# Expert blocks of two mixture-of-experts layers divided in quarters instead of halves, with a ring of 14 weight pieces

### Which function is being tuned?

```python
def swiglu(h, wg, wu, wd):
    return (jax.nn.silu(h @ wg) * (h @ wu)) @ wd

def grouped_experts(hs, idx, wts, w_eg, w_eu, w_ed):
    ...
    counts = jnp.bincount(flat_e, length=N_EXPERTS)
    ...
    ys = lax.map(run_block, (xs, block_e)).reshape(n_blocks * EXPERT_BLOCK, d)
    contrib = ys[dest] * wts.reshape(n_assign)[order][:, None]
    return jnp.zeros((n_tok, d), ys.dtype).at[tok].add(contrib)

def moe_ffn(h, w_router, b_router, w_eg, w_eu, w_ed, w_sg, w_su, w_sd):
    idx, wts = route(h, w_router, b_router)
    routed = lax.map(lambda a: grouped_experts(a[0], a[1], a[2], w_eg, w_eu, w_ed), (h, idx, wts))
    return routed + swiglu(h, w_sg, w_su, w_sd)
```

### What was edited?

A block is now divided in quarters of 32 rows. In layer 0 the first four ranks have 128 slots, in layer 1 they have 96. The other ranks have 160, 128, 96, 64 or 32, and groups of them fill whole blocks. If any part of a block is 32 rows wide, all of the block is issued in parts of 32. That makes 44 blocks in layer 0 (13 whole, 16 in halves, 15 in quarters) and 29 in layer 1 (11 in halves, 18 in quarters). The ring has 14 pieces. To make room in SBUF several tiles share memory, and the gate rows are loaded at the end of the expert stage.

```diff
+ROOM = 3 * NSLOT + 2
...
-FIXED_PIECES = 3 * FIXED - 1
-CLASSES = ((3, 27), (0, 8))
+CLASSES = ((4, (((5, 1, 2), 3), ((4, 2, 2), 6), ((3, 3, 2), 9), ((3, 1), 1), ((3, 3, 3, 3), 1))),
+           (3, (((3, 1), 8), ((2, 2), 10), ((2, 1, 1), 8))))
+Q = 32
...
     def __init__(self, l):
...
+        fixed, groups = CLASSES[l]
+        turns = sorted((x / times, g) for g, (group, times) in enumerate(groups) for x in range(times))
+        order = [q for x, g in turns for q in groups[g][0]]
+        many = [fixed] * FIXED + sorted(order, reverse=True)
+        of = {q: [r for r in range(FIXED, NE) if many[r] == q] for q in set(order)}
+        ranks = list(range(FIXED)) + [of[q].pop(0) for q in order]
+        self.cap = [Q * q for q in many]
...
+        for r in ranks:
+            self.where[r], end = at, at + self.cap[r]
+            self.quarters += [(r, x) for x in range(0, self.cap[r], Q)]
+            while at < end:
+                slots = next(n for n in (P, P // 2, Q) if at % n == 0 and at + n <= end)
+                self.blocks[at // P].append((r, at % P, slots, at - self.where[r]))
+                self.ends[r] = at // P
+                at += slots
         for b, parts in enumerate(self.blocks):
...
+            if any(slots == Q for r, at, slots, first in parts):
+                self.blocks[b] = [(r, at + x, Q, first + x) for r, at, slots, first in parts for x in range(0, slots, Q)]
...
+        more = e.sb(st, f"more_weights{l}", [P, (ROOM - 3 * NSLOT) * PIECE])
+        order = [(slots[(first + 1) % RING], 3), (slots[2], 3), (more, ROOM - 3 * NSLOT), (slots[first % RING], 3), (slots[3], 3)]
+        r.room = [tile[:, x * PIECE:(x + 1) * PIECE] for tile, n in order for x in range(n)]
...
-            b.ac = e.sb(st2, f"act{l}", [P, 2, DE])
+            b.ac = b.sl
...
-        load_gate_rows(sp, a, l, 5, r.rows, s_rows)
-
-        pieces(0, 6)
+        pieces(0, ROOM - 6)
         for i, t in enumerate(tiles):
             sp.wait_ge(s_hta, i + 1)
             sp.dma_start(a["h_rows"][t * P:t * P + P, :], ht[:, i % 2]).then_inc(s_hs[i % 2], 16)
         sp.wait_ge(s_dn, nt)
-        pieces(6, 9)
+        pieces(ROOM - 6, plan.prefetched)
...
+            sp.wait_ge(s_oc, 1)
+            load_gate_rows(sp, a, l, 5, r.rows, s_rows)
+            sp.wait_ge(s_rows, 32)
...
-                    act.wait_ge(s_ac, n - 1)
+                    act.wait_ge(s_h, n - 1)
...
-                if n >= 2:
-                    dve.wait_ge(s_h, n - 1)
```

More of the change, by code:

```diff
@@ L78 @@
 FIXED = 4
-FIXED_PIECES = 3 * FIXED - 1
-CLASSES = ((3, 27), (0, 8))
+CLASSES = ((4, (((5, 1, 2), 3), ((4, 2, 2), 6), ((3, 3, 2), 9), ((3, 1), 1), ((3, 3, 3, 3), 1))),
+           (3, (((3, 1), 8), ((2, 2), 10), ((2, 1, 1), 8))))
+Q = 32
 NOVER = 4
-ROWBLKS = 52
-MAXBLK = 56
+ROWBLKS = MAXBLK = 44
 NOTOKEN, NOROW = 1024.0, 16384.0
-M_IOTA, M_TOK, M_PIDX, M_PIDX1, M_OVER = 0, 128, 132, 133, 134
-M_KROW, M_KCOL, M_RANK, M_OFF = 646, 710, 711, 711 + 2 * MAXBLK
-M_BASE, M_CAP, M_ROW = M_OFF + 2 * MAXBLK, M_OFF + 2 * MAXBLK + 1, M_OFF + 2 * MAXBLK + 2
+M_IOTA, M_TOK, M_PIDX, M_PIDX1 = 0, 128, 132, 133
+M_KROW, M_KCOL, M_RANK, M_OFF = 134, 198, 199, 199 + 4 * MAXBLK
+M_BASE, M_CAP, M_ROW = M_OFF + 4 * MAXBLK, M_OFF + 4 * MAXBLK + 1, M_OFF + 4 * MAXBLK + 2
 NMOE = M_ROW + MAXBLK
@@ L96, in __init__ @@
     def __init__(self, l):
[L97 to L112, removed]
-        for b, parts in enumerate(self.blocks):
[L114 to L118, removed]
+        fixed, groups = CLASSES[l]
[5 more added lines that the diff above has]
+        self.cap = [Q * q for q in many]
+        self.where, self.ends = [0] * NE, {}
+        self.blocks = [[] for b in range(sum(many) * Q // P)]
+        self.quarters = []
+        at = 0
+        for r in ranks:
[6 more added lines that the diff above has]
+                at += slots
+        for b, parts in enumerate(self.blocks):
+            if any(slots == Q for r, at, slots, first in parts):
+                self.blocks[b] = [(r, at + x, Q, first + x) for r, at, slots, first in parts for x in range(0, slots, Q)]
         self.pieces = self.new_pieces(0, (0, 1))
@@ L124, in __init__ @@
         self.at = {x: i for i, x in enumerate(self.pieces)}
+        self.prefetched = next(i for i, x in enumerate(self.pieces) if x[0] >= FIXED)
     def new_pieces(self, b, cs):
         return [(r, c) for c in cs for r, at, slots, first in self.blocks[b] if first == 0]
[L129 to L135, removed]
 ALU = mybir.AluOpType
@@ L200, in build @@
         s_rows_set = kept_sem("y_rows_set")
-        pieces = [kept_sem(f"expert_weights{i}") for i in range(3 * NSLOT)]
+        pieces = [kept_sem(f"expert_weights{i}") for i in range(ROOM)]
         chain = [0, 0]
@@ L1540, in moe @@
         r.yidx = e.sb(st, f"slot_row{l}", [P, nb], I32)
-        r.order = e.sb(st, f"expert_order{l}", [1, 2 * nb], I32)
+        r.order = e.sb(st, f"expert_order{l}", [1, 4 * nb], I32)
         r.over = e.sb(st, f"overflow_table{l}", [1, 3, P], I32)
@@ L1547, in moe @@
         first = PLACE[l, "shared", 0]
-        order = [(first + 1) % RING, 2, first % RING, 3]
-        r.room = [slots[q][:, x * PIECE:(x + 1) * PIECE] for q in order for x in range(3)]
+        more = e.sb(st, f"more_weights{l}", [P, (ROOM - 3 * NSLOT) * PIECE])
+        order = [(slots[(first + 1) % RING], 3), (slots[2], 3), (more, ROOM - 3 * NSLOT), (slots[first % RING], 3), (slots[3], 3)]
+        r.room = [tile[:, x * PIECE:(x + 1) * PIECE] for tile, n in order for x in range(n)]
         with ExitStack() as st2, nc.Block() as block:
@@ L1575, in shared_route_stage @@
     nb = len(plan.blocks)
-    C2 = 2 * nb
+    NQ = 4 * nb
     EC = 4
@@ L1579, in shared_route_stage @@
     con = r.con
-    last_slot = slots[NSLOT - 1]
+    last_slot = slots[3]
     at = [0]
@@ L1596, in shared_route_stage @@
     acT = carve(2 * DE, 2, 2, P)
-    logits = last_slot[0:NE, at[0]:at[0] + nt * P]
+    logits = carve(nt * P)[0:NE]
     s_con, s_wr, s_rt, s_ht, s_hta, s_g, s_sl, s_ac, s_h, s_at, s_dn, s_ya = (sem(f"{x}{l}") for x in (
@@ L1601, in shared_route_stage @@
     s_hs = [sem(f"h_rows_written{i}_{l}") for i in range(2)]
-    s_rows, s_lg, s_S = sem(f"moe_rows_loaded{l}"), sem(f"logits_stored{l}"), sem(f"scores_ready{l}")
+    s_lg, s_S = sem(f"logits_stored{l}"), sem(f"scores_ready{l}")
     e.freed[n] = (s_dn, nt)
@@ L1617, in shared_route_stage, with quarter_ps @@
     less = e.sb(st, f"expert_less{l}", [P, NE])
-    perm = e.sb(st, f"half_of_expert{l}", [P, C2])
+    perm = e.sb(st, f"quarter_of_expert{l}", [P, NQ])
     permT = e.sb(st, f"expert_of_rank{l}", [P, NE])
-    tables = e.sb(st, f"rank_tables{l}", [P, 2, P])
+    tables = carve(2 * P, 2, P)
     posT = e.sb(st, f"positionT{l}", [P, nt * P])
-    posh = e.sb(st, f"half_position{l}", [P, nt, C2])
+    posh = carve(nt * NQ, nt, NQ)
     empty = e.sb(st, f"slot_empty{l}", [P, nb])
-    one = e.sb(st, f"slot_onehot{l}", [P, 2, nt, 2 * EC, 64], FP16)
-    s_m, s_pos, s_posr, s_tp, s_pT, s_less, s_rk, s_perm, s_pmt, s_ph, s_phv, s_ord, s_ordv, s_one, s_tok, s_pl = (
+    one = r.rows[:].bitcast(FP16).rearrange("p v d -> p (v d)").rearrange("p (c x) -> p c x", c=2)
+    one = one[:, :, 0:nt * 4 * EC * Q].rearrange("p c (t q s) -> p c t q s", t=nt, q=4 * EC)
+    s_m, s_pos, s_posr, s_tp, s_pT, s_less, s_rk, s_perm, s_pmt, s_ph, s_phv, s_one, s_tok, s_pl = (
         sem(f"{x}{l}") for x in (
             "masks_ready", "ranks_in_expert_done", "positions_ready", "positions_transposed", "positionsT_stored",
-            "experts_compared", "expert_ranks_done", "halves_ready", "ranks_ready", "half_positions_done", "half_positions_stored", "order_done",
-            "order_stored", "onehot_ready", "tokens_done", "places_done"))
+            "experts_compared", "expert_ranks_done", "quarters_ready", "ranks_ready", "quarter_positions_done", "quarter_positions_stored",
+            "onehot_ready", "tokens_done", "places_done"))
     rank_ps, count_ps = PS[:, 7, 4 * NE:4 * NE + nt * NE], PS[:, 7, 0:NE]
     tok_ps, ccol_ps = PS[:, 7, NE:NE + nb], PS[0:NE, 7, 2 * NE:2 * NE + 1]
-    rkrow_ps, order_ps, place_ps = PS[:, 2, 0:NE], PS[0:1, 2, 2 * NE:2 * NE + C2], PS[:, 7, 2 * NE:4 * NE]
+    rkrow_ps, order_ps, place_ps = PS[:, 2, 0:NE], PS[0:1, 2, NE:NE + NQ], PS[:, 7, 2 * NE:4 * NE]
     def pair_bank(i):
         return 6 if i < 2 else 3
+    def quarter_ps(i):
+        bank, at = ((6, 256), (3, 256), (3, 0), (2, 256))[i]
+        return PS[:, bank, at:at + NQ]
     @block.sync
@@ L1654, in _ @@
         sp.wait_ge(s_dn, nt)
-        pieces(6, 9)
+        pieces(ROOM - 6, plan.prefetched)
         for i in range(2):
             sp.wait_ge(s_hs[i], 16 * (nt // 2))
-        sp.wait_ge(s_S, 1)
-        pieces(9, FIXED_PIECES)
-        sp.wait_ge(s_rows, 32)
     @block.vector
@@ L1716, in _ @@
         e.vlink(V.reduce_sum(kcol[0:NE, 1:2], less[0:NE], AX))
```

(55 more changed lines are left out.)

### What does the profiler show before the change?

The page is one execution under the profiler, slowest core; times in us unless marked ns, Lnnn a source line. Parts: engine busy times, 40 slices in busy tenths (PEclk is TensorE's granted clock), DMA queues, the critical chain, the costliest instruction groups (busy, mean ns, idle before and its releaser), DMA issues. The chain is left out here.

```text
span 2922.0 us, 29728 instructions
## 1 busy us (share of the span) xinstructions
PE 2393.8 (82%) x10534; PEld 1470.0 (50%) x10534; DVE 1043.6 (36%) x2048; ACT 618.2 (21%) x1241; POOL 244.8 (8%) x238
## 2 busy tenths in 40 slices
PE   5998886599997799999999349976697698887881
PEld 3886544478874344444444148854586343333330
DVE  3412555753334342111111373246764331111114
ACT  2322241132222111111111032223243111110100
POOL 0000000000000111111111310000000011111112
PEclk7999887799998799999999669966799899999995
DMA  5213462027623377999999542210143699999984
GB/s 226 87 49 118 168 259 87 16 98 303 246 87 126 133 255 300 421 419 409 402 392 374 192 172 79 87 44 1 44 166 122 247 343 420 419 418 412 410 357 143
DMA packets 108165, 660.93 MB, mean 226 GB/s; under 512 B 22448, under 2 KB 22448, under 8 KB 51056
## 3 DMA queue, kind: packets, MB, share of 16 engines
q1 hardware_dynamic: 75184, 583.45, 50.5%
q0 software_dynamic: 32832, 75.56, 7.0%
HBM read 624.28 MB, written 78.68 MB: 241 GB/s over the span
## 5 line engine op out<-in xcount | busy, mean ns | idle before, releaser
L2007 PE MATMUL banks<-weights,gatheredT 128*64 128x512 f32 (+1 forms) x2096 | 648.6, 600 | 60.2 <-DMA weights<-in_wexp 60.0
L2007 PEld LDWEIGHTS banks<-weights,gatheredT 128*64 128x64 f32 (+1 forms) x2096 | 247.9, 158 | 451.4 <-issue 451.4
L2030 PE MATMUL banks<-weights,actT 128*64 128x512 f32 (+1 forms) x1048 | 329.6, 603 | 26.7 <-DMA weights<-in_wexp 25.4
L2104 DVE COPY actT<-banks 128x256 f32<-128x256 f32 x90 | 38.2, 425 | 642.7 <-PE banks L2017 642.7
L335 PE MATMUL banks<-weights_r,hT_high 128*128 128x512 f32 (+1 forms) x592 | 229.6, 388 | 0.0
L2030 PEld LDWEIGHTS banks<-weights,actT 128*64 128x64 f32 (+1 forms) x1048 | 118.6, 158 | 174.5 <-issue 170.0
L2064 ACT ACTIVATE silu<-banks 128x256 f32<-128x256 f32 x90 | 34.6, 384 | 649.6 <-PE banks L2007 649.6
L1981 POOL DMA_INDIRECT y_rows<-hT,slot_row x90 | 91.1, 1012 | 953.2 <-DVE hT L2111 918.9
L2111 DVE COPY hT<-banks 128x512 f32<-128x512 f32 x90 | 62.3, 692 | 257.3 <-PE banks L2030 257.1
L1915 POOL TENSOR_TENSOR weights<-weights 128x256 f32<-128x256 f32 x6 | 10.4, 1729 | 1580.5 <-ACT weights L1883 1580.5
L333 PE MATMUL banks<-hT_high,weights_high_in 128*128 128x512 f32 (+1 forms) x336 | 127.8, 380 | 14.3 <-DVE weights_r L362 14.3
(11 more groups left out here) (403 smaller groups left out, 3506.6 us busy)
## 6 DMA issues: line engine op xcount, KB each, us to landing
weights<-in_wexp SPq DMA_DIRECT2D x384, 1024.0 KB, 27.2
weights<-in_wseq SPq DMA_DIRECT2D x44, 2048.0 KB
weights<-in_wseq SPq DMA_DIRECT2D x14, 3072.0 KB
y_rows<-constants SPq DMA_DIRECT2D x4, 6656.0 KB, 27.5
h_rows<-weights SPq DMA_DIRECT2D x6, 512.0 KB, 3.7
weights<-in_wseq SPq DMA_DIRECT2D x2, 1088.0 KB
x_resident<-in_x SPq DMA_DIRECT2D x1, 2048.0 KB, 18.5
cv<-mod_rows SPq DMA_DIRECT2D x4, 512.0 KB, 7.6
```

Of the source, the lines that this page charges most:

```text
L2007: last = T.matmul(PS[at:at + many, 2 + p, :], b.xT[:, p, 4 * c + k, at:at + many], weights(rank, c, k), start=c == k == 0, stop=c == 1 and ...
L2030: last = T.matmul(PS[at:at + many, 4 + j, :], b.acT[:, p, k, at:at + many], weights(rank, 2, 2 * k + j), start=k == 0, stop=k == 1)
L2104: V.tensor_copy(b.acT[:, p].rearrange("p k t -> p (k t)"), PS[:, 6, 0:2 * P]).then_inc(s_at, 1)
```

### How long did it take before?

| what | value |
|---|---|
| median of 3 runs | 2923.99 us |
| the profiled execution's own time | 2923.88 us |
| its span | 2922.0 us |
| TensorE busy (matmul) | 2393.8 us, 82% |
| TensorE weight loads | 1470.0 us, 50% |
| VectorE busy | 1043.6 us, 36% |
| ScalarE busy | 618.2 us, 21% |
| expert weights moved | 384 transfers of 1024 KB |
| gate-up products of the experts (2,096 instructions) | 648.6 us |
| down products of the experts (1,048 instructions) | 329.6 us |

### What did the forecast say?

It took TensorE, with the DMA nearly as full, to bound layer 0's expert stage and weight transfers layer 1's. Gains of 38 us in layer 0, 8 in layer 1 and 2 in routing took 2924 to 2876 us, range 2850 to 2906.

### Did it help?

Change in run time: -2.4%.

The changed kernel took 2853.38 us (median of 4 runs, 2846.93 to 2860.63) against 2922.68 us (2921.16 to 2926.04) in the runs of before that it was compared with: a ratio of 0.9756, 95% interval 0.9737 to 0.9776, or 69 us less. Its profiled execution has a span of 2853.9 us against 2922.0.

A forecast was written before the change was run, and what follows sets the result against it.

The forecast's parts named there:

- Four parts of 32 columns run side by side: Expert stages: four 32-column parts were expected to run side by side on TensorE, as two parts in halves do.
- a slower kernel: If only two parts of 32 run side by side: quartered block 24 us, kernel near 3050 us; chance of slower 0.11.
- Weight loads bound a block in quarters, at likely 13 us and at most 14.6: Quartered blocks: 64 loads at 0.137 us, 8.8 us against 7.1, set the block's time; a whole block takes 12.1 us.
- TensorE's work falls by 83 us and the transfers become the bound in layer 0: Layer 0's expert stage: TensorE's work falls from 637 to 554 us, so the stage turns to the DMA's bound.
- The size of that gain, 38 us: Layer 0's expert stage: 38 us counted of at most 65, for queues part idle at both ends and waits of quartered blocks.
- 65 us were called the most to be had: Layer 0, 1060 to 1640 us: 209 MB at 406 GB/s need 515 us instead of 580.
- Layer 1 gains little, as it was at the transfers' bound already: Layer 1's expert stage: only about 8 us, by two more pieces of room and denser blocks at its start.
- 2 us from fewer blocks in the routing: Routing: fewer blocks were to give 2 us.

### Why was the prediction right, and which of its terms were off?

The main cause of the measured outcome is the plan of the blocks. With all of the change but the plan (the 52 and 38 blocks of before put back) the kernel stands at 0.9982 of the kernel before, and with the plan but a ring of 12 pieces at 0.9791; with both it stands at 0.9756. The plan asks for more experts' weights per unit of TensorE's time: the eight blocks behind the first four bring 13 new experts instead of seven. That brings the stage of layer 0 from TensorE's bound to the bound of the weight transfers, from its first blocks on: 610.5 to 558.6 us between the first and the last gate-up product.

- **Four parts of 32 columns run side by side: right.** This was the step on which a slower kernel hung. An instruction of 32 columns costs TensorE 0.119 us, about a fourth of a whole one's 0.449 us.
- **Weight loads bound a block in quarters, at likely 13 us and at most 14.6: wrong.** The loads were counted one after another, 64 at up to 0.137 us. They overlap as the products do: four loads of 32 columns take 0.13 us together, and then no load runs for 0.30 us. The block costs 12.3 us or less. The stage ends at the transfers' bound either way, so this miss hardly shows in the time.
- **TensorE's work falls by 83 us and the transfers become the bound in layer 0: right.** Its busy time within the stage fell from 598 to 516 us. With a quarter of the gate-up products left out on top of the change, the stage fell by only 7.7 us more.
- **The size of that gain, 38 us: too small, it is 52 us.** This term of the sum was mis-sized in two ways. First, 65 us were called the most to be had, from 209 MB between 1060 and 1640 us at 406 GB/s, the mean of a stretch of the kernel before. That mean hides a rate that falls from 420 to 390 GB/s at a full DMA share; after the change the queues move 416 GB/s from 1150 to 1540 us. At 420 GB/s the 209 MB would need 498 us, so by this estimate up to 82 us were to be had. Second, 27 of the 65 us were taken off, mainly for queues that stay partly idle at the start and the end of the stage. But the start is where much of the gain came from: in the first 140 us of the stage the queues move 344 GB/s after the change and 254 before, 12.6 MB more, or 30 us at 420 GB/s.
- **Why it comes out so: the two bounds follow each other in the old plan.** With a quarter of the gate-up products left out of the kernel before, TensorE's busy time in layer 0's stage fell by 70 us, but the stage by 21 us only. When the experts of two blocks each were then moved away from its start, it fell by another 16.5 us. The two more pieces of the ring are worth 5 us. These make 43 of the 52 us; they come from single profiles of different kernels and need not add up exactly. The remaining 9 us were not isolated. A candidate is the hole that the experts of two blocks make in the middle after their move: six slices of 15 us at 302 to 390 GB/s are 6.7 MB short of 420 GB/s, some 16 us by this estimate. The empty slots, of which the new plan has 1,024 fewer in layer 0, are hardly a part of it: 5,632 more of them in the scatters went with a stage only 2.6 us longer.
- **Layer 1 gains little, as it was at the transfers' bound already: right in kind, but mis-sized, 18.2 instead of 8 us.** The ring gives 5.0 us of it. Leaving out a quarter of the gate-up products in the kernel before gave 6.5 us: a stage at the transfers' bound on average still had TensorE's bound at its start (60 of 60 us busy at 286 GB/s). The rest, some 7 us, looks like that of layer 0 by the rates (309 against 286 GB/s at the start, 415 against 408 later), but no run isolated it.
- **2 us from fewer blocks in the routing: not seen.** Outside the expert stages the stretches changed by +2.4, -3.0 and +2.6 us, 2 us more in sum, which is less than single executions of one kernel differ (2846.93 to 2860.63 us for the changed kernel).

So the gain was 69 us where 48 were forecast. Both large terms were too small, and the range of 2850 to 2906 us holds the time of 2853.38 us with 3 us to spare.

### What carries over to other kernels?

Where a stage streams weights through a ring and its mean shows both TensorE and the queues full, cut it at its start: 140 us with TensorE always busy and the queues at 254 GB/s, then a long stretch of full queues, was here two bounds one after the other, and the bytes that the queues didn't move early set the end. Packing more streams of weights into each block of products, and asking for many of them early, then can give more than the cut of products alone: here 47 us in layer 0 with the ring of 12 pieces, against 21 us. When you estimate the most to be had, look at the rate of the transfers slice by slice and not only at the mean of the stretch that is to be improved.

### What did the runs show of the hardware that was not expected?

- Slots that an indirect scatter skips cost almost nothing: with 9,344 more of them, and 10,512 more small packets, the two stages were 2.6 and 1.9 us longer. But the page's count of HBM bytes written went from 65.57 to 103.84 MB, while the queue's own bytes stayed (75.54 and 75.58 MB). The difference of 38.27 MB is 73 x 128 rows of 4 KB, so that line counts the skipped rows in full.
- The queues' rate at a full share isn't one number: with the old plan it fell from 420 GB/s at 1170 to 1300 us to 390 GB/s at 1500 to 1590 us, with a DMA share of 0.99 to 1.02 throughout; with the changed plan it stayed at 413 from 1400 to 1540 us. With a quarter of the gate-up products left out of the kernel before it was 390 from 1400 to 1550 us, and 415 once the experts of two blocks had been moved to the middle, though the last 20 blocks are the same. So a full DMA share doesn't say that the queues move all that they can. The Trainium skill's page "DMA: Bandwidth & Descriptors", section "Specifications", puts the ceiling of the fabric at 435 GB/s and the share of HBM of one core at about 358. Slices of 15 us read up to 424 GB/s here, which agrees with the first; the second was exceeded for hundreds of microseconds (411 GB/s from 1155 to 1573 us), in a program on one core.
- Weight loads of column parts overlap each other: four loads of 32 columns, 0.111 us each, took 0.13 us together.
